# Hybrid decoder block on one core: attention loops over query tiles with both heads in a step

### What is the reference?

```python
# fox heads, for each block of 128 queries
logits = einsum('bqhe,bkhe->bhqk', q[:, s0:s1], k[:, :s1]) * scale + cum[..., s0:s1, None] - cum[..., None, :s1]
p = softmax(where(causal, logits, -inf)); y = einsum('bhqk,bkhe->bqhe', p, v[:, :s1])
# dilated heads: each block of 128 queries sees its own keys and those of the block before it
logits = einsum('bdnqhe,bdnkhe->bdnhqk', qb, kk) * scale + bias
lse = logsumexp(logits); o = einsum('bdnhqk,bdnkhe->bdnqhe', exp(logits - lse), vv)
# later
merged = sigmoid(gate_a) * (ya @ w_branch_a) + sigmoid(gate_b) * (yd @ w_branch_b)
x = x + g1 * (merged @ w_out);  x = x + g2 * hier_moe(...)
```

### What was edited?

The three loops over 16 units become loops over 8 query tiles. TensorE transposes both heads of a tile, then issues the scores of both heads of the next tile, product by product with the heads alternating, then gate matmuls, then the values of both heads. Each head has its own PSUM bank or pair of banks for scores, and the two heads' values lie side by side in bank 4. VectorE and ScalarE make both heads' copies first, then both minima or exponentials, then the extra work; the result of both heads is written by one instruction. The gate quotas are given for tiles.

```diff
@@ -525,16 +525,15 @@
 
             n = 24 * GATE_GROUPS[jp]
             if jp == 0 or jp == 6:
-                ahead, first = 0, 3
+                ahead, first = 0, 2
             else:
                 ahead, first = (24, 0) if group_of_pair(jp) > 0 else (12, 0)
             here = 6 if ahead == 24 else 0
             out, emitted = {-2: here, -1: ahead - here}, ahead
-            share = [0 if u < first else 3 if u == 14 and jp >= 6 else 1 for u in range(16)]
-            for u in range(16):
-                target = ahead + (n - ahead) * sum(share[:u + 1]) // sum(share)
-                out[u] = min(target - emitted, 24 - emitted % 24)
-                emitted += out[u]
+            for q in range(NT):
+                target = ahead + (n - ahead) * max(q - first + 1, 0) // (NT - first)
+                out[q] = min(target - emitted, 24 - emitted % 24)
+                emitted += out[q]
             assert emitted == n
             return out
...
@@ -660,10 +659,10 @@
                     half = n % 2
                     sp.dma_start(d_gate[n // 2, :, half * HALF:(half + 1) * HALF], gate_out[n % 2][:, :]).then_inc(gate_st[n % 2], 16)
 
-        def s_at(u, kw):
-
-            if kw <= HALF:
-                return bank[:, 2 * (u % 2), 0:kw]
+        def s_at(u, kw, g):
+
+            if g >= 0:
+                return bank[:, 2 * (u % 2) + u // 2 % 2, 0:kw]
             b = 2 * (u % 2)
             return bank[:, b:b + 2, :].rearrange("p b n -> p (b n)")[:, 0:kw]
 
...
@@ -859,25 +858,33 @@
                     pe.wait_ge(ln_ok, 4 * jp + n)
                 nc.tensor.matmul(bank[:, 4, :], block_ones, square[:, :], start=True, stop=True).then_inc(ss_pe, 1)
 
-            def scores(u):
-                q, a, k0, kw = units[u]
+            early = g <= 0
+
+            def scores(q):
 
                 pe.wait_ge(qkT_lo_ok, 4 * jp + (2 if g <= 0 and q < 4 else 4))
-                if u >= 2:
-                    pe.wait_ge(min_ok, 16 * jp + u - 1)
-                dst = s_at(u, kw)
-                h = slice(a * E, (a + 1) * E)
+                if g < 0 and q >= 1:
+                    pe.wait_ge(min_ok, 16 * jp + 2 * q)
+                elif q >= 2:
+                    pe.wait_ge(min_ok, 16 * jp + 2 * q - 2)
+                elif q == 1 and early:
+                    pe.wait_ge(norm_ok, 4 * jp + 4)
                 lo = fox_lo if g < 0 else dil_lo
+                _, _, k0, kw = units[2 * q]
                 for c in range(0, kw, HALF):
                     w = min(HALF, kw - c)
                     diag = g < 0 and c <= q * P < c + w
                     for n, (x, y) in enumerate(((qkT_hi, qkT_hi), (qkT_hi, lo), (lo, qkT_hi))):
-                        mm = nc.tensor.matmul(dst[:, c:c + w], x[0][h, q * P:(q + 1) * P], y[1][h, k0 + c:k0 + c + w],
-                                              start=n == 0, stop=n == 2 and not diag)
+                        for a in range(2):
+                            h = slice(a * E, (a + 1) * E)
+                            mm = nc.tensor.matmul(s_at(2 * q + a, kw, g)[:, c:c + w], x[0][h, q * P:(q + 1) * P],
+                                                  y[1][h, k0 + c:k0 + c + w], start=n == 0, stop=n == 2 and not diag)
+                            if n == 2 and g >= 0:
+                                mm.then_inc(qk_pe, 1)
                     if diag:
-                        mm = nc.tensor.matmul(dst[:, q * P:(q + 1) * P], id_bf[:, :], cm_bf[:, :],
-                                              start=False, stop=True)
-                mm.then_inc(qk_pe, 1)
+                        for a in range(2):
+                            nc.tensor.matmul(s_at(2 * q + a, kw, g)[:, q * P:(q + 1) * P], id_bf[:, :], cm_bf[:, :],
+                                             start=False, stop=True).then_inc(qk_pe, 1)
 
             def turn(u):
                 pe.wait_ge(exp_ok, 16 * jp + u + 1)
@@ -897,8 +904,8 @@
                 for n, _ in turns[u]:
                     G = gbase[jp] + n
                     pe.wait_ge((pT_act, pT_dve)[G % 2], G // 2 + 1)
-                if u or jp:
-                    pe.wait_ge(y_ok, 16 * jp + u)
+                if a == 0 and (q or jp):
+                    pe.wait_ge(y_ok, 16 * jp + 2 * q)
                 if u == 0 and g > 0 and jp % 2 == 0:
                     pe.wait_ge(val_ld, VAL_LOADS[g])
                 for b in range(kw // P):
@@ -906,13 +913,13 @@
                         v = v_fox[:, heads0 // 2, b, a * E:(a + 1) * E]
                     else:
                         v = v_dil[:, k0 // P + b, (2 * (jp % 2) + a) * E:(2 * (jp % 2) + a + 1) * E]
-                    mm = nc.tensor.matmul(bank[:, 4, 0:E], probT[u % 2][:, b, :], v,
+                    mm = nc.tensor.matmul(bank[:, 4, a * E:(a + 1) * E], probT[u % 2][:, b, :], v,
                                           start=(b == 0), stop=(b == kw // P - 1))
                 mm.then_inc(pv_pe, 1)
 
             def turn_y(n):
 
-                pe.wait_ge(y_ok, 16 * jp + (4 * n + 5 if n < 3 else 16))
+                pe.wait_ge(y_ok, 16 * jp + 4 * n + 4)
                 for i in range(2):
                     mm = nc.tensor.transpose(bank[:, 4, i * P:(i + 1) * P], y_pair[:, 2 * n + i, :], ident)
                 mm.then_inc(yT_pe, 1)
@@ -934,7 +941,6 @@
                     pe_ada_bg(pe, j)
                 pe_gate(jp, -1)
             scores(0)
-            scores(1)
             if early:
                 sum_squares(3)
                 if bg_of.get(j):
@@ -942,20 +948,21 @@
                 pe_gate(jp, -1)
             if jp == 6:
                 pe.wait_ge(mrg_ev, 2)
-            for u in range(16):
-                turn(u)
-                turned = g < 0 and u in (6, 10, 14)
+            for q in range(NT):
+                turned = g < 0 and q in (2, 4, 6)
+                first = gate_quotas[jp][q] // 2 if g < 0 and q >= 4 else 0
+                turn(2 * q)
                 if turned:
-                    turn_y((u - 6) // 4)
-                elif u:
-                    values(u - 1)
-                if u + 2 < 16:
-                    scores(u + 2)
-                pe_gate(jp, u)
+                    turn_y(q // 2 - 1)
+                pe_gate(jp, q, first)
+                turn(2 * q + 1)
+                if q + 1 < NT:
+                    scores(q + 1)
+                pe_gate(jp, q, gate_quotas[jp][q] - first)
                 if turned:
-                    pe.wait_ge(yT_ok, 4 * (jp - 6) + (u - 6) // 4 + 1)
-                    values(u - 1)
-            values(15)
+                    pe.wait_ge(yT_ok, 4 * (jp - 6) + q // 2)
+                values(2 * q)
+                values(2 * q + 1)
             if g < 0 and jp < 9:
                 turn_y(3)
 
...
@@ -1046,36 +1053,34 @@
             if not early:
                 exps(0)
                 exps(1)
-            for u in range(16):
-                copies(u)
-                act_gate_out(jp, u)
-                if g < 0 and u in (6, 10, 14):
-                    y_out(act, jp, (u - 6) // 4)
-                if u + 2 < 16:
-                    exps(u + 2)
-                if u == 0:
-                    act_gate_sigmoid(jp, -1)
-                if u in (2, 4, 6, 8) and j + 1 < len(jobs):
-                    act_split(act, j + 1, [u // 2 - 1])
-                act_gate_sigmoid(jp, u)
-                if jp == 9 and u in Y_EARLY:
-                    if u == 3:
+            for q in range(NT):
+                copies(2 * q)
+                if g < 0 and q in (2, 4, 6):
+                    y_out(act, jp, q // 2 - 1)
+                copies(2 * q + 1)
+                if q + 1 < NT:
+                    exps(2 * q + 2)
+                    exps(2 * q + 3)
+                act_gate_out(jp, q)
+                act_gate_sigmoid(jp, q - 1)
+                if q in (1, 2, 3, 4) and j + 1 < len(jobs):
+                    act_split(act, j + 1, [q - 1])
+                if jp == 9 and q in Y_EARLY:
+                    if q == 1:
                         act.wait_ge(mrg_ev, 2)
                         act.wait_ge(qkT_lo_ok, 40)
                         act.wait_ge(pv_pe, 144)
                         act.wait_ge(yT_ok, 4)
-                    elif u == 14:
+                    elif q == 6:
                         act.wait_ge(qk_pe, 160)
                         act.wait_ge(yT_ok, 12)
-                    act_y_hi(Y_EARLY[u])
-                if jp == 9 and u == 13:
+                    act_y_hi(Y_EARLY[q])
+                if jp == 9 and q == 4:
                     g_split_hi(0)
-                act_gate_split(jp, u)
-            act_gate_out(jp, 16)
+                act_gate_split(jp, q)
             if g < 0 and jp < 9:
                 y_out(act, jp, 3)
-            act_gate_sigmoid(jp, 16)
-            act_gate_split(jp, 16)
+            act_gate_sigmoid(jp, NT - 1)
 
         def y_out(act, jp, n):
             act.wait_ge(yT_pe, 4 * (jp - 6) + n + 1)
...
@@ -1143,21 +1148,25 @@
```

(92 more changed lines are left out.)

### What does the profiler show before the change?

One profiled execution on the slowest core, in us unless ns is written; L12 is line 12 of the kernel. 1 busy time (PEld: TensorE's weight loads), 2 busy tenths in 40 slices (PEclk: granted clock), 3 DMA queues, 4 the chain that ended last, 5 costly groups with the idle time before them and its releaser, 6 DMA issues.

```text
span 1882.0 us, 26248 instructions
## 1 busy us (share of the span) xinstructions
PE 1697.3 (90%) x8542; PEld 1367.1 (73%) x8542; DVE 1101.5 (59%) x1720; ACT 966.5 (51%) x1523; POOL 388.5 (21%) x340
## 2 busy tenths in 40 slices
PE   7789999999999899999999999289999999999960
PEld 1757786778778778778787788278778887877850
DVE  1534334343422543425256544779999999999947
ACT  2334434442543244535452212178888888888831
POOL 0054344244400000000000000013323232333305
PEclk9989999989999989999999998589999999999985
DMA  9032243325122302020015602289999999999945
GB/s 332 23 101 85 79 119 109 105 68 167 47 63 87 103 23 68 7 62 7 29 57 194 234 23 116 86 298 368 379 363 366 375 372 373 372 375 372 366 157 235
DMA packets 157172, 336.98 MB, mean 179 GB/s; under 512 B 19107, under 2 KB 79679, under 8 KB 156452
## 3 DMA queue, kind: packets, MB, share of 16 engines
q1 hardware_dynamic: 141512, 300.78, 45.1%
q0 software_dynamic: 15008, 34.94, 5.3%
q10 hardware_dynamic: 572, 0.19, 0.0%
HBM read 313.66 MB, written 38.96 MB: 187 GB/s over the span
## 4 chain that ended last, share of the span: by engine, by line
PE 62%; DMA 11%; DVE 10%; issue 8%; ACT 7%; SPq 1%; POOL 0%; DVEq 0%; ACTq 0%; POOLq 0%
PE bank L1340 15%; PE bank L675 12%; PE bank L591 9%; DMA e_raw<-in_w 8%; PE bank L696 6%; PE bank L875 5%; PE bank L909 5%; DVE e_lo L1328 3%; ACT e_hi L1322 3%; PE bank L891 2%; DMA g_raw<-in_w_branch_b 2%; PE bank L860 2%; PE bank L2081 2%; DVE xT_lo L1400 1%; PE bank L2170 1%
## 5 line engine op out<-in xcount | busy, mean ns | idle before, releaser
L1328 DVE TENSOR_TENSOR e_lo<-e_raw,e_hi 128x1024 fp32r<-128x1024 f32 x376 | 446.7, 1223 | 25.9 <-ACT e_hi L1322 24.0
L1322 ACT ACTIVATE e_hi<-e_raw 128x1024 fp32r<-128x1024 f32 x384 | 395.2, 1055 | 99.6 <-DMA e_raw<-in_w 78.0
L1340 PE MATMUL bank<-e_hi,xT_hi 128*128 128x512 f32 x512 | 208.1, 406 | 17.7 <-DVE xT_lo L1400 17.7
L1340 PE MATMUL bank<-e_hi,xT_lo 128*128 128x512 f32 x512 | 201.9, 394 | 0.0
L1340 PE MATMUL bank<-e_lo,xT_hi 128*128 128x512 f32 x512 | 201.3, 393 | 0.0
L1526 POOL COPY idx_now<-slot_tok 128x1 int32 (+1 forms) x32 | 16.4, 513 | 687.1 <-DVE slot_tok L1667 654.9
L675 PE MATMUL bank<-h_hi,qk_hi 128*128 128x512 f32 x320 | 140.4, 439 | 8.4 <-DVE qk_lo L459 8.4
L1340 PEld LDWEIGHTS bank<-e_hi,xT_hi 128*128 128x128 f32 x512 | 97.3, 190 | 49.3 <-issue 23.6
L675 PE MATMUL bank<-h_hi,qk_lo 128*128 128x512 f32 x320 | 127.1, 397 | 0.0
L675 PE MATMUL bank<-h_lo,qk_hi 128*128 128x512 f32 x320 | 127.1, 397 | 0.0
L591 PE MATMUL bank<-h_hi,gw_hi 128*128 128x512 f32 x256 | 112.3, 439 | 5.0 <-DVE gw_lo L630 2.3
(11 more groups left out here) (299 smaller groups left out, 3821.2 us busy)
## 6 DMA issues: line engine op xcount, KB each, us to landing
e_raw<-in_w SPq DMA_DIRECT2D x384, 512.0 KB, 5.6
bg_w<-in_w_ada POOLq DMA_DIRECT2D x16, 1024.0 KB, 5.7
qk_raw<-in_w_in SPq DMA_DIRECT2D x20, 512.0 KB, 8.3
ada_w<-in_w_ada SPq DMA_DIRECT2D x4, 2048.0 KB, 16.8
gw_raw<-in_w_in SPq DMA_DIRECT2D x32, 256.0 KB, 3.0
g_tmp<-d_gate SPq DMA_DIRECT2D x8, 1024.0 KB, 5.1
y_slot<-d_y SPq DMA_DIRECT2D x16, 512.0 KB, 10.4
xt<-in_x SPq DMA_DIRECT2D x4, 1024.0 KB, 18.3
```

The costliest lines, as they stand in the source:

```text
L1322: A.activation(e_hi[i][:, :, :], e_raw[place % 6][:, :, :], ACT.Copy).then_inc(e_hi_ok, 5 if first and i == 7 else 1)
L1328: V.tensor_tensor(e_lo[i][:, :, :], e_raw[place % 6][:, :, :], e_hi[i][:, :, :].bitcast(F32), ALU.subtract).then_inc(e_lo_ok, 1)
L1340: mm = nc.tensor.matmul(dst, lhs[a], rhs[b], start=first and n == 0, stop=last and n == 2)
```

### What were the times without the change?

| | before |
|---|---|
| median of 3 runs | 1881.65 us (1873.35 to 1883.62) |
| the profiled execution's own time | 1885.45 us |
| its span | 1882.0 us |
| TensorE matmul busy | 1697.3 us (90%) |
| VectorE, ScalarE, GpSimd busy | 1101.5, 966.5, 388.5 us |
| mean granted TensorE clock | 0.946 of full |
| scores (L875), attention values (L909) on the chain that ended last | 5%, 5% |

### What happened to the run time?

The edit saved 3.5% of the run time.

| | before | changed |
|---|---|---|
| median | 1879.87 us (4 runs) | 1813.99 us (4 runs, 1811.23 to 1816.87) |
| ratio to before | | 0.9653, 95% interval 0.9621 to 0.9686 |
| span of the profiled execution | 1882.0 us | 1809.4 us |
| attention, first value projection to output gates | 902.39 us | 834.56 us |
| TensorE busy in it / not busy in it | 862.37 / 40.0 us | 794.03 / 40.5 us |

The changed kernel is 66 us faster by the medians, outside the forecast range of 1822 to 1872 us. The two profiled executions lie further apart, 72.6 us: the one before was a slow one for its kernel (1885.45 us) and the one after the fastest of its four (1811.23 us). 67.8 us of the 72.6 lie in the attention.

A forecast was written before the change was run, and what follows sets the result against it. The prediction took TensorE to bound the attention stage. From 1881.65 us it subtracted 57 us for overlapped scores and fewer row switches and added 21 us of stalls, giving about 1846 us, range 1822 to 1872 us.

The forecast's parts named there:

- TensorE sets the pace of the attention: Attention stage: TensorE busy 59.51 of 60 us at full clock, VectorE and ScalarE each about half busy.
- Both heads' scores overlap in the steady loop: Attention score matmuls: two heads' products start together, saving 24 us over four fox pairs and 16 us over 48 dilated heads.
- Fewer changes between 64 and 128 rows: Attention, TensorE: 80 fewer groups switching from 128 to 64 rows and back, worth about 17 us.
- The chain once a tile: Attention tiles: scores, minimum, both exponentials, then transposes; 6.7 us against about 6.2 us of TensorE work; some 21 us lost.
- ScalarE's extra work: Attention, ScalarE: extras ahead of the next copies add waits; no separate size, within the 21 us over ten pairs.
- the gross sum: Attention: overlap in fox pairs (24 us) and dilated heads (16 us) plus fewer row switches (17 us), 57 us before stalls.
- its slower case: Attention: no steady-loop overlap, only 17 us gained, chain over 3 us a pair beyond it; about 1900 us; slower 0.09.
- late copies: Attention, within the slower case: copies that come late cost as much again as the chain's over 3 us a pair.

### Why was the prediction wrong in size?

The main cause of the 66 us is that the score matmuls of the two heads, each on 64 of the array's 128 rows, run side by side. With both heads put on the same 64 rows and all else of the change kept, the kernel took 1873.8 us, and with transposes put between the heads 1873.4 us, against 1814.0 us changed and 1876 us before: take the overlap away and about 60 us of the 66 are gone. Not all of the 60 us is matmul time saved: by the estimate below, 18 us of them go with a lower granted clock where both heads are on the same rows, and 10 us where transposes part them.

The forecast was 1846 us, 36 us faster. Its steps:

- *TensorE sets the pace of the attention.* Right. It is busy 862.4 of 902.4 us before and 794.0 of 834.6 us after, and the fall of its busy time (68.3 us) is the gain of the attention (67.8 us).
- *Both heads' scores overlap in the steady loop, worth 24 us in the fox pairs and 16 us in the dilated ones.* Right, in mechanism and in size. For a fox pair 6.1 us were forecast, and 6.3 to 6.4 us measured at full clock between both heads on the same rows and the changed kernel (80.5 against 74.15 us). For a dilated pair 2.7 us were forecast; one pair, at full clock in both kernels, differed by 3.5 us (69.88 against 66.35 us, of which 2.8 us are busy time), another, at a clock of 0.97 in both, by 2.6 us (64.48 against 61.93 us). The Trainium skill says, in "TensorEngine Tiling (Array Packing)", Key Properties, that different tiles can execute weight loads and matmuls in parallel. The trace agrees: two matmuls of 512 columns start every 0.23 us.
- *Fewer changes between 64 and 128 rows give 17 us.* About right as matmul time. It is 1.7 us a pair; with both heads on the same rows, so with the batching alone, a fox pair's busy time fell by 2.2 us at full clock (81.20 before, 79.01 us). Its length fell by 1.6 us only (82.07 to 80.46 us), as the time not busy grew by 0.6 us. The Trainium skill says, in "TensorEngine Tiling (Array Packing)", Key Properties, that a change of tiling mode drains TensorE. In the trace the first 64-row matmul behind a 128-row one holds its successor up by 0.34 us against 0.23, and the first 128-row matmul on the way back does too (a gate matmul behind the scores of a dilated pair, 228.78 to 229.12 us in the changed kernel).
- *The chain once a tile costs about 21 us in stalls.* This is the step that failed. Over the ten pairs the time in which TensorE was not busy grew from 22.5 to 25.9 us, 3.4 us and not 21; over the whole attention it stayed the same (40.0 and 40.5 us), as projections between the pairs lost 2.9 us of it. The forecast set a chain of 6.7 us with both exponentials in series against 6.2 us of TensorE's own work. But head 0's transposes need the first exponential only, and the second runs under them and under gate matmuls, half of which stand between the two heads' transposes in the last four tiles of a fox pair. And TensorE's own work was larger: from one tile's first transposes to the next one's at the end of the third fox pair it worked 7.6 us without a wait (827.07 to 834.69 us), and the first exponential was ready 0.9 us before the end. Even the forecast's own sum has only 0.5 us of stall in the longest tiles; the 21 us, 2.1 us for every pair, the dilated ones too, were put on for ScalarE's extra work without a working.
- *Nothing was put down for the clock.* This is the other miss. Multiplying each stage's length by what its granted clock lacked, and adding up, gives an estimate of 31 us before, 21 us after, 39 us with both heads on the same rows and 31 us with transposes between them. So some 10 us of the gain in the profiled executions came with a higher granted clock, as in the fourth dilated pair (75.7 us at 0.91 against 66.4 us at 1.00). Part of that recurs: over the whole program the four executions of the changed kernel were granted 0.949 to 0.952, twenty of the kernel before 0.942 to 0.949. No run sets the clock by itself, so what raised it stays open.

With busy time reckoned at full clock, each stage's busy time times its granted clock, the attention has an estimated 833 us before, 815 us with both heads on the same rows and 775 us after. That is 17 us for the batching and 41 us for the overlap, 58 in all where the forecast had 57. So the gross sum held. The forecast of 36 us fell short of 66 because it took off 21 us of stalls, where there were 3, and left out the clock, some 10 us in the profiled executions.

The forecast weighed the order of the other engines only in its slower case, as late copies, and that order has a large price. In the kernel before, with the two heads' scores paired and no other part of the change, the time rose to 1909.6 us: TensorE was not busy for 91.7 us in the attention, because, as its waits read, VectorE and ScalarE stood in a minimum and an exponential of scores not yet there while results and copies that TensorE wanted lay behind them. In the changed kernel, with only VectorE's copy for head 1 moved behind the two minima, the time was 1836.3 us, 22 us more. So the overlap gives its full gain only with an order of the other engines that suits it.

### What carries over to other kernels?

Where matmuls contract over 64 rows and TensorE is the bound, put two that use different halves of the array and different banks behind one another, with no 128-row matmul between: here it took 60 of 1874 us away, an estimated 10 to 18 of them by the higher clock that came along. Then look at each consumer's order: what TensorE needs next must stand ahead of what waits for the new matmuls, or the pairing makes the kernel slower, as it did by 33 us. When estimating a chain against an engine's own work, lay it out by start times, as the links overlap one another, and do it for the short stretches too. A stall that no such layout shows should not be charged.

### What did the runs show of the hardware?

- Two matmuls on different 64-row halves start together even when they are not neighbours in the program. With the heads issued in turn, head 1's first product was issued behind three of head 0, and the records have the two first products starting at 529.48 us, the two second ones at 529.64 us. One 128-row matmul of 128 columns between the heads (the mask) ended this. A fox pair then took 82.83 us in place of 74.15 us at full clock, and the four together 40.9 us more, part of it at a lower clock.
- Two such matmuls cost what one costs, down to 128 columns: the next pair starts 0.11 us later at 128 columns and 0.23 us later at 512, and so does a single one in the kernel before (558.66 to 558.77 us at 128 columns, 890.40 to 890.63 us at 512). On the same rows two of 512 columns take 0.47 us.
- The granted clock sank most where TensorE waited most: 0.94 over the attention with the pairing alone (91.7 us not busy) and 0.98 in the changed kernel (40.5 us). With the heads on the same rows it was 0.96 at 42.8 us not busy and with transposes between them 0.97 at 36.4 us, so waiting alone does not explain it.
